# Latents normalised before the up projections of an MLA layer, and DVE's stick-breaking steps put in another order

## What was changed

The squares of the latents are summed earlier in the down projection, and the latents are multiplied by gain and norm factor in place (`c_norm`), with the factor of the scores, 96 to the power -0.5, put into the queries' variance. ACT then casts them (`c_hi`), and DVE makes the low parts (`c_lo`). Behind the up projections, high parts of queries, keys and values are cast from the PSUM banks, and the low parts are taken from the banks as well; a bank is free when its low part is done, or, for the rotated tiles, when ACT has copied it (`qr_in`). PE's ten filler matmuls ahead of `uq` are gone, ACT's table load for exponentials moves from `ukv` to the start of the down projection. In the first attention layer DVE does `stick_step(t)` ahead of `o_lo` and `softmax_step`, and splits the window keys at t = 6 and not at t = 4.

```diff
+        def latent_values(dst, s, b, par):
+            half = slice(HD * par, HD * (par + 1))
+            src = acc_tile("ukv", 4 * s + 2 + b).rearrange("p (h c) -> p h c", c=HD)[:, par:4:2, :]
+            return dst[:, b, 4 * s + par:4 * s + 4:2, half], src
...
                 elif i == 1:
-                    pe.wait_ge(g("kn_in"), KT)
-                    pe.wait_ge(g("v_in"), 14)
+                    pe.wait_ge(g("kn_lo"), KT)
+                    pe.wait_ge(g("v_lo"), 16)
...
-            tile8(s0 + 2, (s0 + 2) % R, t0 + 2, X)
-            stat_rows(SUM_I["x3"])
+            tile8(s0 + 2, (s0 + 2) % R, t0 + 2, X, between=lambda: stat_rows(SUM_I["x3"]))
             tile8(s0 + 3, (s0 + 3) % R, t0 + 3, X)
+            stat_sum(SUM_I["q"])
             pe.wait_ge(g("c_in"), 1)
-            tile8(s0 + 4, (s0 + 4) % R, t0 + 4, X)
+            tile8(s0 + 4, (s0 + 4) % R, t0 + 4, X, between=lambda: stat_rows(SUM_I["q"]))
             pe.wait_ge(g("c_in"), 2)
             pe.wait_ge(lo_done, s0 + 6)
             for k in range(KT):
                 ins = mm3(acc(t0 + 5), wt(r5, k * P), (x0h[:, k, 0:T], x0l[:, k, 0:T]), k == 0, k == KT - 1)
             ins.then_inc(prod, 1)
-            stat_sum(SUM_I["q"])
+            stat_sum(SUM_I["kv"])
+            def uq_free(n):
+                if n % 3 == 2:
+                    pe.wait_ge(g("qr_in"), n // 3 + 1)
+                else:
+                    pe.wait_ge(g("qn_lo"), 2 * (n // 3) + n % 3 + 1)
             s0, t0 = SLOT0["uq"], TILE0["uq"]
-            spin(10, bank[5][:, 0:T])
-            pe.wait_ge(g("cl_done"), 5)
-            pe.wait_ge(g("kr_in"), 1)
             for s in range(4):
                 pe.wait_ge(lo_done, s0 + s + 1)
                 for u in range(3):
                     n = 3 * s + u
                     if n == 3:
-                        stat_rows(SUM_I["q"])
-                    elif n == 4:
-                        stat_sum(SUM_I["kv"])
-                    elif n == 6:
                         stat_rows(SUM_I["kv"])
-                    if n >= 4:
-                        pe.wait_ge(g("uq_in"), n - 3)
+                        pe.wait_ge(g("kr_in"), 1)
+                    elif n >= 4:
+                        uq_free(n - 4)
+                    else:
+                        pe.wait_ge(g("c_in"), 3 + n)
                     for k in range(QR // P):
+                        if n == 0:
+                            pe.wait_ge(g("cl_done"), k + 1)
                         ins = mm3(acc(t0 + n), wt((s0 + s) % R, k * UQ + u * P), (x1h[:, k, :], x1l[:, k, :]), k == 0, k == QR // P - 1)
                     ins.then_inc(prod, 1)
                 for u in range(4):
                     n = 4 * s + u
                     if n < 4:
-                        pe.wait_ge(g("uq_in"), 9 + n)
+                        uq_free(8 + n)
                     elif u < 2:
-                        pe.wait_ge(g("kn_in"), 2 * (s - 1) + u + 1)
+                        pe.wait_ge(g("kn_lo"), 2 * (s - 1) + u + 1)
                     else:
-                        pe.wait_ge(g("v_in"), 6 + 2 * (s - 1) + (u - 2) + 1)
+                        pe.wait_ge(g("v_lo"), 3 + 6 + 2 * (s - 1) + (u - 2))
                     for k in range(KVR // P):
+                        if n == 0:
+                            pe.wait_ge(g("cl_done"), 3 + k + 1)
...
+            def c_hi(c):
+                if c in (2, 4):
+                    act.wait_ge(g("rB_done"), SUM_I[latent(c)[2]] + 2)
+                else:
+                    act.wait_ge(g("cn_done"), (1, 2, 0, 3)[c])
+                act.copy(x1h[:, c, :], cbuf[:, c, :]).then_inc(g("ch_done"), 1)
             s0, t0 = SLOT0["mdown"], TILE0["mdown"]
             for j in range(6):
                 hi(s0 + j + 3)
+                if j == 0:
+                    act.preload_act_table_set("natural_log_exp_and_others")
                 if j == 1:
                     factor(SUM_I["x3"], rB[:, 0:T])
+                if j == 4:
+                    for c in range(3):
+                        c_hi(c)
                 for c in {1: (0, 1), 2: (2,), 3: (3,), 4: (4,)}.get(j, ()):
                     gn, g0, nm, m = latent(c)
                     act.wait_ge(g("c_in"), c + 1)
-                    act.activation(x1h[:, c, :], cbuf[:, c, :], ACT.Copy, scale=col(gn, g0)).then_inc(g("ch_done"), 1)
                     square(nm, m, cbuf[:, c, :])
-            factor(SUM_I["q"], rBq)
             def rot_hi(r):
                     ins = act.copy(arh[:, o:o + T], rot_buf(r)[0])
                 ins.then_inc(g("rp_hi"), 1)
-            rot_hi(0)
             for s in range(4):
                 hi(SLOT0["uq"] + s + 3)
                 for u in range(2):
                     n = 2 * s + u
-                    act.wait_ge(g("uq_in"), 3 * s + u + 1)
-                    act.copy(arh[:, MQ + T * n:MQ + T * (n + 1)], tmp[n % 4]).then_inc(g("qn_hi"), 1)
-                rot_hi(s + 1)
-                if s == 0:
-                    factor(SUM_I["kv"], rB[:, 0:T])
+                    act.wait_ge(prod, ev("uq", 3 * s + u))
+                    act.copy(arh[:, MQ + T * n:MQ + T * (n + 1)], acc_tile("uq", 3 * s + u)).then_inc(g("qn_hi"), 1)
+                rot_hi(s)
+                act.wait_ge(prod, ev("uq", 3 * s + 2))
+                if s >= 1:
+                    act.wait_ge(g("rp_lo"), s)
+                act.copy(rot_buf(s + 1)[0], acc_tile("uq", 3 * s + 2)).then_inc(g("qr_in"), 1)
+                if s == 1:
+                    for c in (3, 4):
+                        c_hi(c)
+            rot_hi(4)
             t0 = TILE0["ukv"]
             for s in range(4):
-                if s == 2:
-                    act.preload_act_table_set("natural_log_exp_and_others")
                 hi(SLOT0["ukv"] + s + 3)
                 for u in range(2):
                     n = 2 * s + u
-                    act.wait_ge(g("kn_in"), n + 1)
-                    act.copy(arh[:, MK + T * n:MK + T * (n + 1)], tmp[n % 4]).then_inc(g("kn_hi"), 1)
+                    act.wait_ge(prod, ev("ukv", 4 * s + u))
+                    act.copy(arh[:, MK + T * n:MK + T * (n + 1)], acc_tile("ukv", 4 * s + u)).then_inc(g("kn_hi"), 1)
                 for b in range(NB):
-                    values(6 + 2 * s + b, b, bank[(t0 + 4 * s + 2 + b) % 4], 4 * s, ev("ukv", 4 * s + 2 + b))
+                    act.wait_ge(prod, ev("ukv", 4 * s + 2 + b))
+                    for par in range(2):
+                        dst, src = latent_values(vh, s, b, par)
+                        act.copy(dst, src).then_inc(g("v_hi"), 1)
...
+            def variance(n, times=1):
                 v.wait_ge(g("stat_sum_done"), n + 1)
-                v.tensor_scalar(var[:, 0:NB], bank[6 if SUMS[n][0] in PE_SUMMED else 7][:, 0:NB], 1.0 / WIDTH[SUMS[n][0]], RMS_EPS, ALU.mult, ALU.add).then_inc(g("var_done"), 1)
+                v.tensor_scalar(var[:, 0:NB], bank[6 if SUMS[n][0] in PE_SUMMED else 7][:, 0:NB], times / WIDTH[SUMS[n][0]],
+                                times * RMS_EPS, ALU.mult, ALU.add).then_inc(g("var_done"), 1)
...
-                if t == 4:
+                if t == 6:
                     v.wait_ge(g("kb_hi"), 1)
...
+                if t < NH + 3:
+                    stick_step(t)
                 if 6 <= t <= NH + 4 and t % 2 == 0:
                     o_lo((t - 6) // 2)
                 if t >= NH:
                     softmax_step(t - NH, 0, NH, wph, wpl)
-                if t < NH + 3:
-                    stick_step(t)
...
+            def c_norm(c):
+                gn, g0, nm, m = latent(c)
+                if m == 0:
+                    v.wait_ge(g("stat_rows_done"), SUM_I[nm] + 2)
+                    v.wait_ge(g("sq_done"), SQ0[nm] + SUMS[SUM_I[nm]][1])
+                v.scalar_tensor_tensor(cbuf[:, c, :], cbuf[:, c, :], col(gn, g0), bank[7][:, 0:T],
+                                       ALU.mult, ALU.mult).then_inc(g("rB_done") if c in (2, 4) else g("cn_done"), 1)
             def c_lo(c):
-                gn, g0, nm, m = latent(c)
                 v.wait_ge(g("ch_done"), c + 1)
-                v.scalar_tensor_tensor(x1l[:, c, :], cbuf[:, c, :], col(gn, g0), x1h[:, c, :].bitcast(F32),
-                                       ALU.mult, ALU.subtract).then_inc(g("cl_done"), 1)
-                add_square(nm, m)
+                v.tensor_tensor(x1l[:, c, :], cbuf[:, c, :], x1h[:, c, :].bitcast(F32), ALU.subtract).then_inc(g("cl_done"), 1)
...
-                    c_lo(0)
-                elif 2 <= j < 5:
+                elif j == 2:
                     c_in(j)
-                    c_lo(j - 1)
+                    add_square("q", 1)
+                    add_square("q", 2)
+                    lo(s0 + j + 3)
+                elif j == 3:
+                    c_in(j)
+                    variance(SUM_I["q"], (HD + RD))
+                    lo(s0 + j + 3)
+                elif j == 4:
+                    for c in range(3):
+                        c_norm(c)
```

(79 more changed lines are left out.)

## The computation

```python
def rmsnorm(x, g):
    y = x * lax.rsqrt(jnp.mean(x * x, axis=-1, keepdims=True) + 1e-6)
    return y * g

def stick_breaking_attention(q, k, v):            # 8 heads of 64
    z = jnp.einsum('bhqd,bshd->bhqs', q_blk, k) * d ** -0.5
    log_beta = jax.nn.log_sigmoid(z)
    log_1m_beta = jnp.where(causal, jax.nn.log_sigmoid(-z), 0.0)
    between = lax.cumsum(log_1m_beta, axis=3, reverse=True) - log_1m_beta
    w = jnp.where(causal, jnp.exp(log_beta + between), 0.0)
    return jnp.einsum('bhqs,bshd->bqhd', w, v)

def mla_mixer(h, positions, w_down, q_norm, w_uq, kv_norm, w_ukv, w_o):
    down = h @ w_down                             # 1024 -> 384 + 256 + 32
    c_q, c_kv, k_rope = down[..., :384], down[..., 384:640], down[..., 640:]
    q = (rmsnorm(c_q, q_norm) @ w_uq).reshape(B_, S, 16, 64 + 32)
    q_nope, q_rope = q[..., :64], rope(q[..., 64:], positions)
    kv = (rmsnorm(c_kv, kv_norm) @ w_ukv).reshape(B_, S, 16, 64 + 64)
    k_nope, v = kv[..., :64], kv[..., 64:]
    k_rope = rope(k_rope, positions)              # shared by all heads
    return mla_attention(q_nope, q_rope, k_nope, k_rope, v) @ w_o   # scores * (64 + 32) ** -0.5
```

## Where the time went without the edit

| what | value |
|---|---|
| time, median of 3 | 964.73 us (964.71 to 966.6) |
| time of the profiled execution | 964.9 us |
| its span in the profile | 962.9 us |
| PE busy | 929.3 us (97%) |
| DVE busy | 720.1 us (75%) |
| ACT busy | 553.2 us (57%) |
| granted TensorE clock, mean | 0.989 of full |

### One profiled run, no edit

How to read it: one execution, slowest core, us unless ns; L and a number is a source line. 1 busy time by engine, 2 the same in 40 slices (tenths; PEclk the granted TensorE clock), 3 DMA queues, 4 the chain that set the end, 5 groups by cost and what they waited for, 6 DMA issues and landing times.

```text
span 962.9 us, 18009 instructions
## 1 busy us (share of the span) xinstructions
PE 929.3 (97%) x6271; PEld 844.6 (88%) x6271; DVE 720.1 (75%) x1420; ACT 553.2 (57%) x1105; POOL 51.7 (5%) x53
## 2 busy tenths in 40 slices
PE   6999999999999999989999999999689999999997
PEld 5999998888899999888888888889678888888887
DVE  4999767888866566687888886567888788888652
ACT  4793566655554455765665564445486656556442
POOL 1046300000000010000000000001000000000000
PEclk9999999999999999989999999999899999999999
DMA  9443436666656566203666666664230566666661
GB/s 235 121 120 103 151 110 179 188 197 191 182 169 186 157 177 192 81 2 99 185 199 192 188 178 188 187 186 141 87 89 2 152 192 180 180 192 189 185 188 49
DMA packets 275605, 148.51 MB, mean 154 GB/s; under 512 B 5994, under 2 KB 273243, under 8 KB 275547
## 3 DMA queue, kind: packets, MB, share of 16 engines
q1 hardware_dynamic: 274618, 146.02, 52.5%
q0 software_dynamic: 608, 1.52, 0.6%
q10 hardware_dynamic: 320, 0.20, 0.1%
HBM read 146.39 MB, written 1.06 MB: 153 GB/s over the span
## 4 chain that ended last, share of the span: by engine, by line
PE 69%; issue 20%; DVE 6%; ACT 4%; DMA 1%; POOL 0%; ACTq 0%; POOLq 0%; DVEq 0%
PE bank L499 25%; PE bank L498 11%; PE bank L482 9%; PE bank L483 8%; PE bank L484 8%; PE bank L501 1%; PE bank L489 1%; DVE wlo L1604 1%; PE bank L509 1%; PE bank L917 1%; DMA un<-in_pre_mix_norm 1%; ACT whi L1166 1%; PE bank L557 1%; DVE x L2134 1%; DVE ar L2229 0%
## 5 line engine op out<-in xcount | busy, mean ns | idle before, releaser
L499 PE MATMUL bank<-x,whi 128*128 128x512 f32 x1177 | 404.1, 396 | 0.0
L498 PE MATMUL bank<-x,wlo 128*128 128x256 f32 x1036 | 289.7, 280 | 0.0
L1604 DVE TENSOR_TENSOR wlo<-raw,whi 128x1024 fp32r<-128x1024 f32 (+3 forms) x184 | 203.5, 1123 | 73.4 <-ACT whi L1166 73.4
L499 PEld LDWEIGHTS bank<-x,whi 128*128 128x128 f32 x1177 | 211.3, 188 | 40.0
L1166 ACT CAST whi<-raw 128x1024 fp32r<-128x1024 f32 (+3 forms) x184 | 175.5, 966 | 57.3 <-PE bank L484 35.9
L498 PEld LDWEIGHTS bank<-x,wlo 128*128 128x128 f32 x1036 | 195.4, 189 | 6.3
L1753 DVE TENSOR_TENSOR wlo<-raw,whi 128x1024 fp32r<-128x1024 f32 x108 | 132.0, 1222 | 23.8 <-ACT whi L1255 23.8
L482 PE MATMUL bank<-x,whi 128*128 128x256 f32 (+1 forms) x421 | 124.2, 295 | 9.2 <-DVE un L2225 6.1
L483 PE MATMUL bank<-x,whi 128*128 128x256 f32 (+1 forms) x421 | 121.6, 289 | 0.0
L484 PE MATMUL bank<-x,wlo 128*128 128x256 f32 (+1 forms) x421 | 121.5, 289 | 0.0
L499 PE MATMUL bank<-ar,whi 128*128 128x512 f32 x330 | 115.5, 398 | 0.0
(11 more groups left out here) (234 smaller groups left out, 1452.4 us busy)
## 6 DMA issues: line engine op xcount, KB each, us to landing
raw<-in_ffn_w_gate SPq DMA_DIRECT2D x44, 512.0 KB, 4.6
raw<-in_ffn_w_up SPq DMA_DIRECT2D x44, 512.0 KB, 3.9
raw<-in_ffn_w_down SPq DMA_DIRECT2D x32, 448.0 KB, 4.3
raw<-in_w_gate SPq DMA_DIRECT2D x22, 512.0 KB, 4.7
raw<-in_w_up SPq DMA_DIRECT2D x22, 512.0 KB, 4.3
raw<-in_w_in SPq DMA_DIRECT2D x20, 512.0 KB, 3.9
raw<-in_even_w_in SPq DMA_DIRECT2D x18, 512.0 KB, 4.7
raw<-in_ffn_w_down SPq DMA_DIRECT2D x16, 512.0 KB, 4.3
```

The costliest lines, as they stand in the source:

```text
L498: pe.matmul(o[:, 0:T], w[1], x[:, 0], start=False, stop=False, skip_group_check=True)
L499: ins = pe.matmul(o[:, 0:2 * T], w[0], x, start=first, stop=last, skip_group_check=True)
L1604: ins = v.tensor_tensor(l_, x, h_.bitcast(F32), ALU.subtract)
```

## Timing with the edit

Faster: a run takes 0.79% less time than it did.

The changed kernel takes 958.45 us, the median of 4 runs (958.14 to 958.93), against 964.9 us for the kernel before on the same chip: a ratio of 0.9921, with a 95% interval of 0.9907 to 0.9935. It is 6.4 us faster; 12.7 us were forecast.

A forecast was written before the change was run, and what follows sets the result against it. It took DVE, not PE, to set the pace where the change acts. 6.4 - 1.6 + 1.5 + 3.0 + 1.4 = 10.7 us, plus 2 us in stick-breaking, gave 12.7 us less: 952 us, range 946 to 957.5.

The forecast's parts named there:

- keys and values: Four MLA rounds after the query projection: two DVE operations less a round, 3 us, and no table-load wait, 1.4 us.
- stick-breaking: First attention layer: the new order moves DVE's two 1.15 us waits behind the next head's work, counted as 2 us.
- Query rounds: Four rounds of MLA's query projection: three DVE operations less and a hidden cast wait, 6.4 us, less 1.6 us.
- a hidden wait: Query projection: rotating a round ahead of the split hides DVE's wait for ACT's cast, 0.5 us a round.
- the key latents: Second query round: their multiplications and low parts, four DVE operations of about 0.4 us, fall there, costing 1.6 us.
- The front of the first round: Ahead of the first query round: no DVE wait for the norm factor (1.35 us idle) and earlier statistics, 1.5 us.
- the longer hold of the banks: Eight MLA rounds: PE, ACT and DVE take turns, each round grows by 1.5 us, 973 us; chance of slower 0.03.
- DVE's two waits of 1.15 us: Stick-breaking: DVE's waits for the window keys and one output pair, to move behind the next head's work, 2 us.

The follow-up runs named there:

- MLA's part alone: The changed kernel with DVE's stick-breaking order and the step of the window keys put back as before: 959.16 us, ratio 0.9924.

## Review

### Why the prediction was right in direction and half the size

The change made the kernel 6.4 us faster, 958.45 against 964.9 us, a ratio of 0.9921 (0.9907 to 0.9935). The main cause is DVE's shorter list (its program, which it works off in order) in MLA: from the last residual sum ahead of it to its first softmax step the time fell from 63.11 to 56.15 us, by 7.0 us. For the query rounds the list was shown to be the cause by putting three products of DVE, as long as those that the change removed, back into each round: that stretch grew by 3.6 us. The other 3.4 us are read from the timelines alone. With MLA's part alone the ratio was 0.9924, as with the whole change, so the reordered stick-breaking gave nothing that can be seen.

The forecast of 952 us was 12.7 us under 964.73. The measured time lies 0.95 us above the upper end of its range; taken on the base of the forecast, 964.73 x 0.9921 = 957.1 us, it lies just inside it. The two terms that failed are keys and values, 3.0 us short, and stick-breaking, 3.2 us short. Term by term:

- Query rounds: three read-outs less and a hidden wait, 6.4 us, less 1.6 us for the key latents, so 4.8 us. Measured 4.6 us (24.31 to 19.72). The pace was indeed DVE's, and the third round fell by 1.61 us, as the forecast has it for a round. That the sum of four came out so near is in part luck: the first round fell by 2.87 us in place of 1.6, the second by 0.42 in place of nothing, and the last grew by 0.31 us in place of losing 1.6, because one low part more and two waits for ACT (0.47 and 0.93 us) now end it.
- The front of the first round, 1.5 us. Measured 1.0 us, from the last residual sum to DVE's first operation on queries, 23.15 to 22.14 us.
- Keys and values, 4.4 us, from DVE's two operations less a round and the wait for ACT's table load. Measured 1.4 us (15.65 to 14.29). This term was mis-sized. The operations left, but DVE was no longer the limit throughout. PE stood 2.86 us for the first bank of keys, which is now held until DVE has made its low part. Its clock then fell to half for a round; with fillers in that wait the stretch was 1.2 us shorter. And PE's 12 filler matmuls (their result is read by nothing) and its first scores now came behind the last tile, where DVE waited 1.68 us for them; without the fillers the stretch was 1.4 us shorter. Together that would be 2.6 of the missing 3.0 us, if the two add up, which no run tested. The prediction had named the longer hold of the banks as a way to lose time, and then counted nothing for it.
- Stick-breaking, 2 us. Measured: the stage, from the negation of the sinks to the first residual sum behind the heads, was 1.2 us longer in the two traces (47.24 and 48.45 us). But with MLA's part alone, so in the old order, the stage took 48.75 us, and in three more traces with the new order 48.57 to 48.77 us, so the difference between the orders isn't clear of zero. The step that failed was that DVE's two waits of 1.15 us could be moved behind the next head's work without cost. DVE was ahead by about 1.5 us for some steps, of the 2 us forecast. But the low part of the window keys moved from step 4 to step 6, and in PE's list the window scores that need it stand ahead of a later head's sums. PE idled 2.10 us, and its matmuls ran at half clock for about 16 us. With that low part in step 5 the stage took 42.66 us and the kernel 953.41 us, a ratio of 0.9859. With the wait left in place but filled with matmuls it took 43.62 us. So the late keys, by the clock (4.8 us) far more than by the wait (1.0 us), took all that the new order could have given. With the keys in step 5 that would have been more than was forecast, 42.66 us against 47.24 and 48.75 with the old order; but the clock fell to half in both traces of the old order too, so how much of it is the order and how much the clock, no run separates.

The terms fall short by 0.2, 0.5, 3.0 and 3.2 us, 6.9 in all; 0.6 us that the changed kernel was ahead before any edit acts make up for a part; as far as is known that is luck.

### What to carry to other kernels

When an operation of a paced list is moved later, look for who waits for its output and what stands behind that wait in the waiting engine's list; a side branch (here the window keys) can hold the main chain. Once the list that sets the pace is shortened, ask again which engine ends last in each round: buffers that are now held for longer, and fillers that stood in a gap, come to lie in the path. Price an idle gap of TensorE by its length and by the work done at half clock behind it, as the two gaps filled here show (2.10 us, worth 4.8 us, and 2.86 us, worth 1.2 us). Where nothing waited for PE the clock cost nothing: in the third query round of the changed kernel it was low too (0.71 from 680 to 684 us), and DVE's round was the shortest of the four, 3.82 us.

### What the runs showed of the hardware

An idle 2.10 us of PE cost 4.8 us through the clock and about 1.0 us by the delay itself. From within that gap on the granted clock was 0.50, the lower of the two levels of 1.2 and 2.4 GHz, and PE's matmuls ran at it for some 16 us, although PE was counted as busy in nearly all of that time; it was these slow matmuls that ACT (2.50 us) and DVE behind it (2.90 us) then waited for. With PE filled in that gap the clock was 1.00 throughout, and the stage 4.8 us shorter. The Trainium skill, in "TensorE: Matmul & The Clock Gate", Part 1, describes the low rate as the default that activity releases. The two levels agree with the trace.

At half clock the busy shares don't tell how much is done. From 416 to 420 us the changed kernel shows 4.00 us of PE and 4.00 us of weight loads in 4 us with 21 matmuls; the kernel with the window keys in step 5 shows 3.92 and 3.25 us with 30 matmuls at full clock. The Trainium skill, in "Perfetto Trace Analysis", section "Identifying the Most-Contended Engine", calls matmul busy time no good measure of how near a kernel is to its limit, and puts the matmul work done against the peak (MFU) and the busy share of the weight loads in its place. What it says of matmul busy time agrees with these rows. The share of the weight loads is no better where the clock is low: a load takes 0.20 us there (4.00 us for 20) and 0.12 us at full clock (3.25 us for 28).

The fall of the clock isn't the same in every execution of one kernel. Of the kernel with fillers in the wait for the first bank of keys, two executions took 954.4 us at a mean clock of 0.994 and two 958.1 us at 0.987. The one with a trace was at 0.987, and there the clock was at half in stick-breaking. That the others were spared there fits the size of the difference, but no trace shows it. The two kernels in which PE didn't stand idle for the window keys had 0.994 to 0.996 in all eight executions; the changed kernel, and the one with three products put back, had 0.983 to 0.988 in all nine.
